# A hybrid decoder trunk: identity from GpSimd, another order of the first weight requests, and tile 1's preparation moved inside the first block

### Which function is being tuned?

```python
def short_gated_conv(xa, gb, gc, conv_w):
    h = gc * xa
    hp = jnp.pad(h, ((0, 0), (CONV_WIDTH - 1, 0), (0, 0)))
    return gb * sum(conv_w[k] * hp[:, k:k + S] for k in range(CONV_WIDTH))

# multiscale_pool: per group, trailing mean over 2/4/8/16 tokens minus the
# token itself, then a 128x128 linear map pool_w[g], then a per-channel scale

def even_layer(h, w_in, conv_w, pool_w, pool_scale, w_out):
    xa, gb, gc, za, xp, zp = jnp.split(h @ w_in, ...)          # 1024 -> 3072
    ya = short_gated_conv(xa, gb, gc, conv_w) * jax.nn.silu(za)
    yb = multiscale_pool(xp, pool_w, pool_scale) * jax.nn.silu(zp)
    return jnp.concatenate([ya, yb], axis=-1) @ w_out

def odd_layer(h, w_in, ln_g, ln_b, w_s, b_s, w_out):
    u, v, z = jnp.split(h @ w_in, 3, axis=-1)
    v = layernorm(v, ln_g, ln_b)
    # per chunk of 128 tokens and head: sv = tril(w_s) @ v + b_s
    return (u * sv * jax.nn.silu(z)) @ w_out

for i in range(2):
    h = rmsnorm(x, pre_norm[i])
    m = (even_layer if i % 2 == 0 else odd_layer)(h, ...)
    x = x + rmsnorm(m, post_norm[i])
```

### Which lines change?

GpSimd makes the bf16 identity with an affine_select on the zeroed vbuf, where it was loaded as float32 and cast by VectorE; the constant tensor loses those columns. The first weight request no longer waits for row 1 to have landed; the second now stands behind row 1's variance. wx 0 and plw stand behind w0 3, w0 4 and the halo's steps. Four warm matmuls are put between tile 0's last transposes and the second half of first_half. In block 0, fold 0, fold 3, conv 3, the halo's A 3 and row 2 of tile 1 change places, and VectorE does its part of B(0, 2) where the new step "late" stands, behind tile 1's transposes. The load of tile 1's first row waits for w0 7 where it waited for w0 6.

```diff
-NA2 = 384
+NA2 = 256
...
-          ("sq", 0, 0), ("var", 0, 0), ("w0", 0, 0), ("w0", 0, 1), ("sq", 0, 1), ("var", 0, 1), ("pre", 0, 0), ("sq", 0, 2), ("var", 0, 2),
+          ("sq", 0, 0), ("var", 0, 0), ("w0", 0, 0), ("sq", 0, 1), ("var", 0, 1), ("w0", 0, 1), ("pre", 0, 0), ("sq", 0, 2), ("var", 0, 2),
           ("pre", 0, 1), ("tr", 0, 0), ("sq", 0, 3), ("var", 0, 3), ("tr", 0, 1), ("pre", 0, 2),
-          ("pre", 0, 3), ("tr", 0, 2), ("tr", 0, 3), ("wx", 0, 0), ("plw", 0, 0), ("w0", 0, 3),
-          ("sq", -1, 0), ("var", -1, 0), ("pre", -1, 0), ("w0", 0, 4), ("w0", 0, 2), ("wx", 0, 1), ("w0", 0, 6), ("w0", 0, 7),
+          ("pre", 0, 3), ("tr", 0, 2), ("tr", 0, 3), ("w0", 0, 3), ("w0", 0, 4),
+          ("sq", -1, 0), ("var", -1, 0), ("pre", -1, 0), ("wx", 0, 0), ("plw", 0, 0), ("w0", 0, 2), ("wx", 0, 1), ("w0", 0, 6), ("w0", 0, 7),
...
-            st += [("A", 0, 0), ("tr", -1, 0), ("fold", 0, 0), ("ldp", 1, 0), ("ldp", 1, 1)]
-            st += [("A", 0, 1), ("A", -1, 0), ("A", -1, 1), ("conv", 0, 0), ("conv", 0, 1)]
+            st += [("A", 0, 0), ("tr", -1, 0), ("ldp", 1, 0), ("ldp", 1, 1)]
+            st += [("A", 0, 1), ("fold", 0, 0), ("A", -1, 0), ("A", -1, 1), ("conv", 0, 0), ("conv", 0, 1)]
...
-            st += [("A", 0, 3), ("A", -1, 3), ("sq", 1, 2), ("var", 1, 2), ("tr", 1, 0), ("tr", 1, 1), ("B", -1, 2), ("fold", 0, 3)]
-            st += [("sq", 1, 3), ("var", 1, 3), ("pre", 1, 2), ("conv", 0, 3), ("B", 0, 2), ("pre", 1, 3), ("tr", 1, 2)]
-            st += [("tr", 1, 3), ("B", -1, 3), ("B", 0, 3)]
+            st += [("A", 0, 3), ("sq", 1, 2), ("var", 1, 2), ("A", -1, 3), ("tr", 1, 0), ("tr", 1, 1), ("B", -1, 2)]
+            st += [("sq", 1, 3), ("var", 1, 3), ("pre", 1, 2), ("fold", 0, 3), ("pre", 1, 3), ("conv", 0, 3), ("B", 0, 2), ("tr", 1, 2)]
+            st += [("tr", 1, 3), ("late", 0, 2), ("B", -1, 3), ("B", 0, 3)]
...
                     if s == ("ldp", 1, 0):
-                        e.wait_ge(s_w0[6], 16)
+                        e.wait_ge(s_w0[7], 16)
...
-                    if s == ("ldp", 0, 0):
-                        e.dma_start(out=cst2[:, 0:128], in_=cst2_d[:, 0:128]).then_inc(s_id, 16)
...
                     if k == 0 and j == 3:
+                        warm(4)
                         first_half(1)
...
+                if s == ("B", 0, 2):
+                    continue
+                if kind == "late":
+                    kind, s = "B", ("B", k, j)
...
-                        e.wait_ge(s_id, 16)
-                        e.tensor_copy(out=identb[:, :], in_=identf).then_inc(s_ident, 1)
...
+            e.wait_ge(s_warm, 1)
+            e.affine_select(out=identb[:, :], in_=vbuf[:, 0, 0:128], pattern=[[-1, 128]], base=0, channel_multiplier=1,
+                            compare_op=ALU.not_equal, fill=1.0).then_inc(s_ident, 1)
...
-                    if j == 0:
-
-                        e.wait_ge(*loaded("ldp", 0, 1))
```

More of the change, by code:

```diff
@@ L228, in build_nc @@
         psO = ps("psO", [128, D], F32)
-        s_cst, s_id, s_blk, s_wst, s_bsb, s_plw = [
-            sem(n) for n in ("cst_in", "ident_in", "blk_in", "wst_in", "bsb_in", "plw_in")]
+        s_cst, s_blk, s_wst, s_bsb, s_plw = [
+            sem(n) for n in ("cst_in", "blk_in", "wst_in", "bsb_in", "plw_in")]
         s_gpo = [sem(f"gpo{l}_in") for l in range(2)]
@@ L267, in build_nc @@
         rcnt = lambda g: small[:, 282 + g * 16:298 + g * 16]
-        identf = cst2[:, 0:128]
-        maskv = cst2[:, 128:256]
-        blk = cst2[:, 256:384]
+        maskv = cst2[:, 0:128]
+        blk = cst2[:, 128:256]
         wxp = Wv[:, 4:8, :]
@@ L372, in _ @@
                     if s == ("ldp", 1, 3):
-                        e.dma_start(out=cst2[:, 128:384], in_=cst2_d[:, 128:384]).then_inc(s_blk, 16)
+                        e.dma_start(out=cst2[:, :], in_=cst2_d[:, :]).then_inc(s_blk, 16)
                         e.wait_ge(s_wo0[1], 16)
@@ L1035, in _host_consts2 @@
     c = np.zeros((128, NA2), np.float32)
-    c[:, 0:128] = np.eye(128, dtype=np.float32)
     s = np.arange(128)
-    c[:, 128:256] = (s[:, None] <= s[None, :]).astype(np.float32)
-    c[:, 256:384] = (s[:, None] % 32 == s[None, :] % 32).astype(np.float32)
+    c[:, 0:128] = (s[:, None] <= s[None, :]).astype(np.float32)
+    c[:, 128:256] = (s[:, None] % 32 == s[None, :] % 32).astype(np.float32)
     return c
```

### What did one profiled run look like?

One profiled execution on the slowest core, in us unless ns is written; L12 is line 12 of the kernel. 1 busy time (PEld: TensorE's weight loads), 2 busy tenths in 40 slices (PEclk: granted clock), 3 DMA queues, 4 the chain that ended last, 5 costly groups with the idle time before them and its releaser, 6 DMA issues.

```text
span 941.5 us, 16121 instructions; the slowest of 8 cores (938.7 to 941.5 us)
## 1 busy us (share of the span) xinstructions
PE 922.2 (98%) x4666; PEld 436.0 (46%) x4666; DVE 589.7 (63%) x993; ACT 426.7 (45%) x1103; POOL 430.8 (46%) x375
## 2 busy tenths in 40 slices
PE   5999999999999999999999999999999999999997
PEld 3544444444444444444444444444444444444443
DVE  3485687968868786786845555464555645555435
ACT  4363545454454535545264354544545355353312
POOL 6342434554343444436536363544535535355342
PEclk9999999999999999999999999999999999999999
DMA  9998344496233352524979434233243324441152
GB/s 181 189 193 219 112 118 135 107 171 187 68 135 107 96 134 92 176 69 108 223 163 188 148 113 134 83 120 112 92 134 126 99 90 114 111 135 46 57 146 112
DMA packets 62022, 121.05 MB, mean 129 GB/s; under 512 B 6624, under 2 KB 35680, under 8 KB 61936
## 3 DMA queue, kind: packets, MB, share of 16 engines
q1 hardware_dynamic: 53024, 103.10, 36.6%
q0 software_dynamic: 8912, 16.91, 12.3%
HBM read 103.34 MB, written 33.55 MB: 145 GB/s over the span
## 4 chain that ended last, share of the span: by engine, by line
PE 94%; DMA 2%; DVE 1%; issue 1%; ACT 1%; POOL 0%; DVEq 0%; SPq 0%; POOLq 0%; ACTq 0%
PE psG L446 57%; PE psO L589 22%; PE psG L546 12%; PE psG L559 2%; DMA Win<-win 1%; PE psG L589 1%; DMA ring<-x 1%; DVE tmpw L798 0%; PE psG L523 0%; ACT xs L625 0%; DVE hT L732 0%; DVE hT L752 0%; PE psG L533 0%; PE psG L568 0%; POOL small L955 0%
## 5 line engine op out<-in xcount | busy, mean ns | idle before, releaser
L446 PE MATMUL psG<-hT,Win 128*128 128x512 bf16 (+1 forms) x2592 | 571.7, 377 | 3.7 <-DMA Win<-win 2.8
L446 PEld LDWEIGHTS psG<-hT,Win 128*128 128x128 bf16 x2592 | 251.3, 98 | 288.4 <-issue 6.9
L991 POOL TENSOR_TENSOR ring<-ring,tmpo 128x1024 f32<-128x1024 f32 x60 | 147.9, 2465 | 84.2 <-DVE tmpo L920 84.2
L700 ACT ACTIVATE tmpo<-psO 128x1024 f32<-128x1024 f32 x60 | 61.2, 1020 | 122.9 <-PE psO L589 122.8
L589 PE MATMUL psO<-Wout,yT 128*128 128x512 bf16 x512 | 115.7, 379 | 0.0
L985 POOL TENSOR_TENSOR small<-small 128x1 f32<-128x1 f32 x64 | 42.9, 670 | 157.1 <-DVE small L896 154.2
L546 PE MATMUL psG<-Wv,hT 128*128 128x512 bf16 x512 | 113.1, 379 | 0.2 <-DVE tmpa L851 0.2
L625 ACT ACTIVATE xs<-ring,small 128x256 bf16<-128x256 f32 x224 | 93.5, 497 | 26.3 <-POOL small L955 26.3
L589 PE MATMUL psO<-Win,yT 128*128 128x512 bf16 x464 | 104.9, 379 | 0.0
L673 ACT ACTIVATE vbuf<-psG,small 128x512 bf16<-128x512 f32 x64 | 46.3, 773 | 119.3 <-DVE small L836 119.3
L980 POOL TENSOR_TENSOR yT<-tmpa,tmps 128x512 bf16<-128x512 f32 x64 | 80.7, 1271 | 32.9 <-DVE tmps L842 32.5
(11 more groups left out here) (87 smaller groups left out, 778.4 us busy)
## 6 DMA issues: line engine op xcount, KB each, us to landing
ring<-x SPq DMA_DIRECT2D x72, 512.0 KB, 5.2
ring<-x SPq DMA_DIRECT2D x224, 128.0 KB, 4.1
x<-ring SPq DMA_DIRECT2D x32, 512.0 KB, 3.8
out<-ring SPq DMA_DIRECT2D x31, 512.0 KB, 2.8
Win<-win POOLq DMA_DIRECT2D x8, 512.0 KB, 13.3
Win<-winz POOLq DMA_DIRECT2D x8, 512.0 KB, 14.0
Wout<-wout POOLq DMA_DIRECT2D x4, 512.0 KB, 21.5
Wv<-winv POOLq DMA_DIRECT2D x4, 512.0 KB, 15.5
```

The source lines that it names most:

```text
L446: i = e.matmul(out=dst, lhsT=Win[:, slot, dk, :], rhs=rhs[:, dk, :], start=(dk == 0), stop=(dk == 7))
L700: e.activation(out=tmpo[nOut[s] % 2][:, :], in_=pso(k, j), func=AF.Square, scale=RD, accum_out=c_pss(k, j)).then_inc(a_po, 1)
L991: e.tensor_tensor(out=x_in[:, :], in0=x_in[:, :], in1=tmpo[n % 2][:, :], op=ALU.add).then_inc(g_add, 1)
```

### What were the times without the change?

| what | before |
|---|---|
| timed run, shortest of three | 943.84 us |
| timed run, median of three | 1021.27 us |
| profiled execution, its own time | 943.01 us |
| span of its slowest core | 941.5 us |
| spans of its 8 cores | 938.7 to 941.5 us |
| mean granted TensorE clock of the cores | 0.994 to 0.999 |
| TensorE busy | 922.2 us (98%) |
| VectorE, ScalarE, GpSimd busy | 589.7, 426.7, 430.8 us |
| TensorE's share of the chain that ended last | 94% |

### What was predicted before the run?

The prediction took TensorE as the bound, busy 922.2 of 941.5 us, with only idle time and slow matmuls recoverable. Start 1.2 us plus block 0 1.8 us, 3.0 us off 943.84 us, gave 940.8 us, between 937.5 and 944.5 us.

### What happened to the run time?

New time over old: 0.9956, so close to no change.

The changed kernel takes 940.22 us (median of six runs, 939.38 to 941.67), beside 945.33 us of the kernel before. The ratio is 0.9956, 95% interval 0.9941 to 0.9972, which is about 4 us of 945. Two of the six runs of the kernel before (1021.27 and 1055.78 us) were disturbed; such runs are left out of the ratio and of all that follows, and the other four have a median of 944.26 us.

The account below looks back on a forecast made before the run.

Parts of the forecast that it names:

- the sum: Whole kernel: start about 1.2 us plus block 0 1.8 us, together 3.0 us off 943.84 us.
- The start: First projections of tile 0: second weights at most 0.5 us sooner plus half of 1.3 us of clock, about 1.2 us.
- the second weights' landing: Start, where TensorE waits 2.46 us: second input weights expected at most 0.5 us sooner, the identity's transfer being gone.
- half of 1.3 us from the clock: 48 matmuls behind the second weights: four more warm matmuls may keep the clock, half of the 1.3 us lost.
- The first request: Start: the first input weights would be requested about 1.4 us sooner.
- the second was feared at 11 us: Start: second weights requested only behind row 1's variance, near 11 us where it was near 9.
- Block 0: TensorE's waits of 1.59 us for ScalarE's rows and 0.70 us for VectorE's copy: 1.8 of 2.3 us counted as won.
- Row 2's square: Block 0, tile 1: moved ahead of the halo copy, it starts about 1.5 us sooner than 59.19 us.
- The 0.70 us for moving VectorE's part of B(0, 2) behind tile 1's transposes: Block 0: this move takes away TensorE's 0.70 us wait for VectorE's last copy into hT.
- The feared case: Slower side: second request lands 2 us late, clock falls longer, tile 1's rows slip with the weights; ends at 946.5 us.
- moving the map weights costs nothing: Map weights requested behind others: adds no bytes and costs nothing on the path.

### Why the prediction came out right, and where its reasons did not

It gave 940.8 us, between 937.5 and 944.5, and 940.22 us was measured. The main cause of the gain, about 4 us, is that TensorE gets tile 0 and then tile 1 sooner, so that its own work, which takes 859.9 us from the first output projection to the end in both kernels, starts 3.1 us sooner (77.49 us beside 80.59 us, mean of eight cores of one profiled execution each). Over the runs of later experiments the mean span of the cores went from 942.4 us before to 938.6 us. Made in three steps, this is 0.9 us for the moves inside block 0 alone, 1.9 us more for the gate of tile 1's rows together with the map weights' order, and 1.0 us more for the identity, the first two weight requests and the warm matmuls. Undone alone from the changed kernel, block 0's moves cost 1.5 us.

So the place of the gain was right, TensorE's idle time and slow matmuls ahead of tile 1's work, and so was the sum in the main (3.0 us forecast, 3.1 us in the pair of profiles and about 4 us in the runs). Its parts were not those that were counted: no gain from the added warm matmuls is shown, and the gate was not in the sum at all. That these misses roughly cancel is luck.

- **The start was put at 1.2 us; in the two traces it is 1.38 us, and its split was wrong.** It was to be at most 0.5 us from the second weights' landing and half of 1.3 us from the clock. The 48 matmuls behind the second weights start 1.14 us sooner (19.12 beside 20.26 us), 0.85 us sooner on the six cores that had no slow matmuls ahead of them before (19.08 beside 19.93 us). They take 5.40 us where the mean was 5.64 us. In a later pair of profiles, the changed kernel and the same with identity, first requests and warm matmuls put back, the whole start differs by 0.8 us (halo's transposes at 24.93 and 25.74 us).
- **The identity's transfer and the earlier request were to bring at most 0.5 us.** With the identity loaded again the mean span was 0.7 us longer, with the two requests as before 0.4 us longer. With both put back and the added warm matmuls taken out it was 1.0 us longer, and the 48 matmuls started 0.8 us later (20.41 beside 19.59 us). Each piece alone is at the edge of what the spread of the runs allows; together they hold. The first request was to come 1.4 us sooner and came 0.9 us sooner in the mean; the second was feared at 11 us and began at 9.98 us. That bytes set the landing fits: the DMA share is 1.02 to 1.11 in every window of 5 us from 10 to 40 us on the slowest core of both profiles (0.94 to 1.12 on the other cores), and the 48 matmuls started at 19.52 us with the old requests, beside 19.59 us with the new. This is a fit and not a proof.
- **The added warm matmuls were to save half of 1.3 us of lost clock. This step failed.** Core 0 did lose 1.67 us to the clock in these 48 matmuls before (7.07 beside 5.40 us; the 1.3 us came from pricing them at 119 ns each, and at full clock they take 5.40 us, 112 ns each), but only two of eight cores lost any in them (7.07 and 5.65 us), and two others lost about 1.6 us each in the 16 ahead of them (3.57 and 3.46 us beside 1.91). The mean loss was 0.64 us a core, 0.40 of it ahead of the place where warm matmuls were added. Without them the 48 took 5.40 us on all eight cores and the mean span was 0.2 us longer, which is not told from zero. The Trainium skill ("TensorE: Matmul & The Clock Gate", section "Part 1: The HAM clock gate") says that the number of slow matmuls changes from run to run of one kernel. Here it changes between the cores of one execution, 5.40 to 7.07 us for the same 48; from run to run no pair of profiles here shows it, since the changed kernel was profiled twice and took 1.91 and 5.40 us on all cores both times.
- **Block 0 was put at 1.8 us; the traces have 1.72 us between the halo's transposes and the first output projection, and undoing the moves cost 1.5 us.** Mean waits a core fell from 1.88 to 0.76 us for ScalarE's rows and from 0.82 to 0 us for the copy into hT, less 0.31 us for fold 0's copy and 0.24 us for fold 3's weights, which are new. Row 2's square was to start 1.5 us sooner and started 3.5 us sooner on the slowest core (55.70 beside 59.19 us), but row 3's square then waited 0.97 us for its row to land. The 1.72 us is from one execution each: in the second profile of the changed kernel the rows' wait is 1.02 us and that for fold 3's weights 0.64 us (up to 1.42 us on a core), the largest new one, and the same stretch takes 53.98 us, beside 55.29 us with block 0's moves undone, where the first pair had 53.04 and 54.76 us.
- **The 0.70 us for moving VectorE's part of B(0, 2) behind tile 1's transposes was mis-sized.** It was read as a wait to be taken off the old order. With the other moves made and this one undone, the mean span is 3.1 us longer, and 1.6 us longer than with all of them undone: VectorE stood 3.33 us for a copy that ScalarE now makes later, and TensorE 2.39 us for hT, the transposed rows, behind it.
- **The gate for tile 1's first row was left out of the sum.** The load of that row, with row 1's behind it, now waits for the weights w0 7 where it waited for w0 6. The old gate lets rows 0 and 1 out at 34.6 to 36.3 us and the new one at 37.2 to 38.7 us. The last request of tile 1's rows, which follows the arrival of w0 9, ends at 46.87 us instead of 49.07 us, part of it from the earlier start. On one and the same start (halo's transposes at 25.74 and 25.76 us), with the new gate and map order the first request went out at 39.57 us in the mean instead of 36.32 us, and the last ended at 48.69 us instead of 50.34 us: the likely reason is that w0 9 met two rows fewer on the DMA engines. The map weights' order alone, put back in the changed kernel, moved neither (38.49 and 47.84 us, beside 38.81 and 48.01 us), so these times follow the gate. The Trainium skill ("DMA: Bandwidth & Descriptors", section "Issuing engines are not separate DMA queues") says that transfers started from different engines run on the same 16 DMA engines and interleave; it fits that GpSimd's weights came sooner when SyncE's rows were let out later, and that the DMA share is 0.98 to 1.13 in every window of 5 us between 20 and 60 us in these two kernels. With the gate and the map weights' order both put back on top of the three pieces of the start, the mean span rose by 1.9 us (939.6 to 941.5 us); the order alone, put back in the changed kernel, did not raise it (938.2 beside 938.6 us). So the gate is the likely holder of this part, but it was not undone by itself, and that it works only together with something else stays open.
- **The feared case, tile 1's rows landing behind the weights, exists, on the old start.** With block 0's moves alone ScalarE waited 2.94 us for row 2 on core 4, with the halo's copy stuck behind it, and TensorE 1.34 us for that; the gain was 0.9 us in the mean span, with a ratio (0.9982 to 1.0003) that doesn't tell it from none. It was the gate with the map weights' order that took this away and not the earlier start: with these two changed and the start as late as here (25.74 and 25.76 us), no core has TensorE's wait behind the halo's copy, where it was 0.84 us in the mean, and the wait for ScalarE's rows falls from 1.90 to 1.09 us; a wait for fold 3's weights of 0.53 us and one for fold 0's copy of 0.31 us come in.
- **That moving the map weights costs nothing** held: undoing it changed the mean span by -0.4 us.

The parts undone one by one do not add up to the 2.4 us that all but block 0's moves are worth: 0.7, 0.4, 0.2 and -0.4 us make 0.9 us. Whether the gate, which was not undone by itself, is the rest isn't shown.

### What carries over to other kernels?

An engine here takes its steps in the order of its list, so moving a step ahead pays only if what it waits for comes sooner too: a square put ahead of a small copy stood 2.94 us for its row, the copy behind it stood too, and TensorE lost 1.34 us. When the DMA engines are full, the gate of a transfer that is not yet needed is worth trying as a control of its own: where two rows were let out 3.25 us later, the next two went out 1.65 us sooner. Price a set of moves with each one undone from the full set, since one that looks worth 0.7 us may be what keeps the others from costing 1.6 us.

### What was not expected of the hardware?

In one execution the clock was low on some cores and not on others, at different places (granted clock in windows of 5 us from 10, 15 and 20 us: 0.66, 0.75 and 0.91 on core 4; 1.00, 1.00 and 0.67 on core 0): in the kernel before, core 0 took 7.07 us for the 48 matmuls at 20.47 us and core 4 took 5.40 us for the same at 21.40 us, after 3.46 us for its first 16. Core 4's timeline of the kernel before:

```profile
17.65 3.46 PE L446 MATMUL psG<-hT,Win 128*128 128x256 bf16 x16 [1.14 <-DMA Win<-win]
...
21.40 5.40 PE L446 MATMUL psG<-hT,Win 128*128 128x256 bf16 x48
```

One core's trace is thus a poor price for the clock: the slowest core alone gave 1.67 us where the mean over the cores for these 48 was 0.24 us. And the kernel before had cores 2 us longer in the sets of the experiments (942.4 us) than in its one profiled execution (940.5 us), where the changed kernel had 1.1 us (938.6 us, beside 937.5 us over its six first runs); since the kernel before was not profiled again, where those 2 us lie was not seen.
